# Attention outputs turned by transposes, their halves added by ScalarE and VectorE

**Trace summary.** The page is one execution under the profiler, slowest core; times in us unless marked ns, Lnnn a source line. Parts: engine busy times, 40 slices in busy tenths (PEclk is TensorE's granted clock), DMA queues, the critical chain, the costliest instruction groups (busy, mean ns, idle before and its releaser), DMA issues. The chain is left out here.

```text
span 2388.6 us, 28638 instructions
## 1 busy us (share of the span) xinstructions
PE 2307.2 (97%) x11648; PEld 1936.7 (81%) x11648; DVE 1069.0 (45%) x1433; ACT 896.6 (38%) x1420; POOL 265.9 (11%) x276
## 2 busy tenths in 40 slices
PE   7999999989999999999999989899999999999998
PEld 7886788878888678887777878777888888888887
DVE  4313388844432348883624233324334334443433
ACT  4222387843322258872434042313212222222232
POOL 0096200000029500000002110000000000000000
PEclk9999999999999999999999999999999999999999
DMA  5111000032311000003311110132111111114331
GB/s 195 36 54 35 1 1 1 1 115 99 114 54 53 18 1 1 1 1 124 141 38 53 36 45 18 62 107 88 53 53 53 37 51 53 53 39 182 103 126 71
DMA packets 104051, 141.35 MB, mean 59 GB/s; under 512 B 11574, under 2 KB 64998, under 8 KB 103942
## 3 DMA queue, kind: packets, MB, share of 16 engines
q1 hardware_dynamic: 103942, 139.84, 17.8%
HBM read 123.05 MB, written 16.78 MB: 59 GB/s over the span
## 5 line engine op out<-in xcount | busy, mean ns | idle before, releaser
L190 PE MATMUL ps<-w_hi,hT_hi 128*128 128x512 f32 (+1 forms) x1760 | 683.1, 388 | 15.6 <-PEq L89 6.0
L192 PE MATMUL ps<-w_hi,hT_lo 128*128 128x512 f32 (+1 forms) x1760 | 676.9, 385 | 0.0
L191 PE MATMUL ps<-w_lo,hT_hi 128*128 128x512 f32 (+1 forms) x1760 | 676.4, 384 | 0.0
L180 DVE TENSOR_TENSOR w_lo<-w_raw,w_hi 128x2048 fp32r<-128x2048 f32 x90 | 207.7, 2308 | 574.6 <-ACT w_hi L164 572.1
L190 PEld LDWEIGHTS ps<-w_hi,hT_hi 128*128 128x128 f32 x1760 | 334.6, 190 | 82.7 <-issue 11.7
L192 PEld LDWEIGHTS ps<-w_hi,hT_lo 128*128 128x128 f32 x1760 | 334.5, 190 | 64.9
L191 PEld LDWEIGHTS ps<-w_lo,hT_hi 128*128 128x128 f32 x1760 | 335.1, 190 | 63.9 <-issue 0.5
L164 ACT ACTIVATE w_hi<-w_raw 128x2048 fp32r<-128x2048 f32 x72 | 137.7, 1913 | 533.4 <-PE ps L192 533.4
L190 PE MATMUL ps<-hT_hi,w_hi 128*128 128x512 f32 x832 | 325.3, 391 | 5.0 <-DVE X L2352 2.7
L192 PE MATMUL ps<-hT_hi,w_lo 128*128 128x512 f32 x832 | 325.0, 391 | 0.0
L191 PE MATMUL ps<-hT_lo,w_hi 128*128 128x512 f32 x832 | 324.9, 391 | 0.0
(11 more groups left out here) (193 smaller groups left out, 2376.3 us busy)
## 6 DMA issues: line engine op xcount, KB each, us to landing
w_raw<-in_w_in SPq DMA_DIRECT2D x22, 1024.0 KB, 5.1
w_raw<-in_ffn_w_up SPq DMA_DIRECT2D x44, 512.0 KB, 5.1
w_raw<-in_ffn_w_down SPq DMA_DIRECT2D x22, 1024.0 KB, 4.9
x_mid<-X SPq DMA_DIRECT2D x24, 512.0 KB, 2.9
w_raw<-in_gla_w_in SPq DMA_DIRECT2D x12, 1024.0 KB, 5.3
X<-in_x SPq DMA_DIRECT2D x16, 512.0 KB, 7.0
w_raw<-in_w_out SPq DMA_DIRECT2D x8, 1024.0 KB, 6.5
X<-x_mid SPq DMA_DIRECT2D x16, 512.0 KB, 7.0
```

Of the source, the lines that this page charges most:

```text
L180: engine.tensor_tensor(self.p.w_lo[:, slot, 0:size], self.p.w_raw[:, slot, 0:size], plane(self.p.w_hi[:, slot, 0:size]), ALU.subtract).the ...
L190: nc.tensor.matmul(out, a_hi, b_hi, start=first, stop=False)
L191: nc.tensor.matmul(out, a_hi, b_lo, start=False, stop=False)
L192: return nc.tensor.matmul(out, a_lo, b_hi, start=False, stop=last)
```

**Timings so far.**

| what | before |
|---|---|
| busy: PE, DVE, ACT | 2307.2, 1069.0, 896.6 us |
| of 100 us inside the first attention (310 to 410): PE, DVE, ACT | 99.50, 87.44, 80.53 us |
| starts of four turns of an output pair (L938) | 372.68, 379.43, 385.74, 391.75 us |
| ScalarE's copy of the outputs, 128x256 (L1014), median | 375 ns |
| VectorE's remainder, 128x512 (L1082), median | 681 ns |
| VectorE's gating, 128x64 (L1097), median | 272 ns |

**Task.**

```python
def attend(qblk):
    sc = jnp.einsum('bqkgd,bskd->bkgqs', qblk, k).astype(jnp.float32) * scale
    p = jax.nn.softmax(sc, axis=-1).astype(v.dtype)
    return jnp.einsum('bkgqs,bskd->bqkgd', p, v)
...
y_b = gqa_axial_attention(q, k, v, q_norm_g[l], k_norm_g[l], tables) * jax.nn.silu(g_b)
```

**Modification.** The product with the stacked identities becomes two plain transposes of 128x128, which leave the two halves side by side in bank 6. At each odd tile from the fifth on, ScalarE, after its exponential, copies one half of each output to SBUF (`both`); VectorE waits for that copy, adds the other half from PSUM, waits for its own addition, and multiplies from SBUF instead of PSUM. The stacked identity and its semaphore go away.

```diff
--- before.py
+++ after.py
@@ -805,7 +805,7 @@
         self.nmx = prog.at("nmx", [P, 64], kb + 92)
         self.sm = prog.at("sm", [P, 64], kb + 92.25)
         self.inv = prog.at("inv", [P, 64], kb + 92.5)
-        self.pair_ident = prog.at("pair_ident", [P, HD], kb + 92.75)
+        self.both = prog.at("both", [P, 2, HD], prog.S + 0.25)
         self.PT_hi = prog.at("PT_hi", [P, 2, TT, 2 * P], 16, F32R)
         self.PT_lo = prog.at("PT_lo", [P, 2, TT, 2 * P], 48, F32R)
         self.PR = [prog.at(f"PR{i}", [P, SEQ], kb_) for i, kb_ in
@@ -821,7 +821,8 @@
         self.lo_done = prog.sem("head_lo_done")
         self.v_hi = prog.sem("v_hi")
         self.v_lo = prog.sem("v_lo")
-        self.ident_made = prog.sem("pair_ident_made")
+        self.added = prog.sem("o_added")
+        self.o_half = prog.sem("o_half")
         self.s_ready = prog.sem("s_ready")
         self.max_done = prog.sem("max_done")
         self.exp_done = prog.sem("exp_done")
@@ -849,10 +850,9 @@
 
         return PT[:, m // 2 % 2, 4 * half:4 * half + 4, m % 2 * P:(m % 2 + 1) * P]
 
-    def out_cols(self, g, j):
-
-        c = g % 2 * P + j * HD
-        return self.p.ps[:, 6, c:c + HD]
+    def out_parts(self, g):
+
+        return self.p.ps[:, 6, g % 2 * 2 * P:(g % 2 + 1) * 2 * P].rearrange("p (j s d) -> p j s d", j=2, s=2)
 
     def turns_head(self, n):
 
@@ -932,11 +932,9 @@
             if g >= 1:
                 pe.wait_ge(self.o_done, 2 * g)
             pe.wait_ge(self.lo_done, heads)
-            if g == 0:
-                pe.wait_ge(self.ident_made, 1)
             for j in range(2):
-                mm = nc.tensor.matmul(self.out_cols(g, j), self.OT[:, g % 2, j * P:(j + 1) * P], self.pair_ident[:],
-                                      start=True, stop=True)
+                c = (g % 2 * 2 + j) * P
+                mm = nc.tensor.transpose(prog.ps[:, 6, c:c + P], self.OT[:, g % 2, j * P:(j + 1) * P], prog.ident[:])
             mm.then_inc(self.o_ready, 1)
 
         def ya_src(t, k):
@@ -1012,6 +1010,12 @@
                 if g >= 2:
                     act.wait_ge(self.o_ready, g - 1)
                 nc.scalar.activation(self.OT[:, g % 2, :], prog.ps[:, 7, 0:256], ACT.Copy).then_inc(self.ot_taken, 1)
+            if n % 2 == 1 and n >= 5:
+                g = (n - 5) // 2
+                act.wait_ge(self.o_ready, g + 1)
+                if g:
+                    act.wait_ge(self.o_done, 2 * g)
+                nc.scalar.activation(self.both[:], self.out_parts(g)[:, :, 0, :], ACT.Copy).then_inc(self.o_half, 1)
             if n >= NT:
                 for g in range(2 * (n - NT), 2 * (n - NT) + 2):
                     self.ya.act(act, g)
@@ -1047,8 +1051,6 @@
 
     def dve_first(self, dve):
         prog, nc = self.p, self.p.nc
-        nc.vector.tensor_tensor(self.pair_ident[:], prog.ident[:, 0:HD], prog.ident[:, HD:P], ALU.add
-                                ).then_inc(self.ident_made, 1)
         for i in range(2 * KV):
             dve.wait_ge(self.hi_done, i + 1)
             nc.vector.tensor_tensor(self.KT_st[HD:P, i // 2, i % 2 * 512:(i % 2 + 1) * 512],
@@ -1090,11 +1092,15 @@
                 g = (n - 5) // 2
                 dve.wait_ge(self.o_ready, g + 1)
                 dve.wait_ge(self.inv_done, 2 * g + 2)
+                dve.wait_ge(self.o_half, g + 1)
+                nc.vector.tensor_tensor(self.both[:], self.out_parts(g)[:, :, 1, :], self.both[:], ALU.add
+                                        ).then_inc(self.added, 1)
+                dve.wait_ge(self.added, g + 1)
                 for j in range(2):
                     m = 2 * g + j
                     head, t = m // TT, m % TT
                     dst = G[:, t, head * HD:(head + 1) * HD]
-                    nc.vector.scalar_tensor_tensor(dst, self.out_cols(g, j), self.inv[:, m:m + 1], dst, ALU.mult,
+                    nc.vector.scalar_tensor_tensor(dst, self.both[:, j, :], self.inv[:, m:m + 1], dst, ALU.mult,
                                                    ALU.mult).then_inc(self.o_done, 1)
 
 
```

**Predicted.** It took TensorE as the bound in the score-tile loop, VectorE and ScalarE close behind. Longer pairs with a head turn gave +14 us over 14 heads, less 1 or 2: 2401 us, 8 in 10 between 2387 and 2411.

**Outcome.** The kernel now needs 0.82% more time.

| | median, us | runs |
|---|---|---|
| before | 2388.21 (2384.73 to 2390.41) | 6 |
| changed | 2407.64 (2403.04 to 2412.05) | 6 |

The changed kernel is slower by 19.4 us, ratio 1.0082 (95% interval 1.0068 to 1.0096). The profiled execution took 2412.05 us, the longest of the six, with a span of 2410.3 us.

A forecast was written before the change was run, and what follows sets the result against it.

The forecast's parts named there:

- The step that carried it: VectorE, waiting for ScalarE's copy behind the exponential, then adding and multiplying, starts its next row maximum some 0.8 us later.
- this loop: Late maximum delays exponential, output copy and ScalarE's head split; VectorE's head remainder then holds up the next maximum.
- A head: Four pairs of score tiles in the attention loop: from 25.5 to some 26.5 us.
- The pairs with a head turn: 28 pairs where half the next head's queries is turned: loop about 7.4 us against 6.4 to 6.75.
- The pairs without one: Pairs with no turn of the next head's queries: about 5.9 us against 6.0 to 6.3, a small gain.
- 14 heads that pay: Heads in the attention loop whose pairs lengthen: +14 us, less 1 or 2 for the last heads.
- TensorE as the bound: In the loop over 64 score tiles TensorE is nearly always busy and so the bound, VectorE and ScalarE close behind.
- its saving: TensorE's two transposes for the stacked products: 0.15 us per pair, 9.6 us over 2 x 32 pairs, if TensorE sets the pace.
- The way to the other side: About 2382 us if ScalarE's copy comes early, VectorE's delay stays within 0.75 us idle in plain pairs, and TensorE keeps pace.

**Why the prediction was right, and where it was not.**

**The main cause.** The change put an addition, and a wait for a copy that ScalarE makes only after its exponential, in front of VectorE's next row maximum. In pairs of tiles in which half of the next head's queries is turned as well (pairs with a head turn, two in a head), the time from VectorE's reciprocal to that maximum went from 0.44 us to 1.29 in the first and 1.16 in the second. The maximum starts a chain (exponential, outputs' copy and the next head's split on ScalarE, its remainder on VectorE, next maximum) that sets the pace there now. With the copy moved ahead of the exponential, and so without idle time at the wait, the kernel took 2396.49 us; with the addition left out and the wait kept 2395.70; with both 2407.64; with neither (the second half then not added) 2388.29, against 2389.31 before. Both terms are the cause.

The sum comes out in the trace. Four pairs, the work of a head, grew by 1.34 us. Before the change the chain had some 0.12 us to spare in a pair with a head turn, since the split then waited for TensorE's turn of the queries. The added times of both pairs less that, 0.85 + 0.72 - 0.24, make 1.33 us. With the addition alone it is 0.34 + 0.34 - 0.24 = 0.44, and 0.44 was measured; with the wait alone 0.54 + 0.38 - 0.24 = 0.68, and 0.69 was measured. So both together cost more (18.3 us against the same runs of the kernel before) than the 7.2 and 6.4 us of the kernels with one of them: what was to spare is used up once and not twice. 12 heads of the two attentions pay it, which gives the 16.1 us by which the attentions grew. The rest of the 18.3 or 19.4 us lies outside them and its cause is open; it also blurs the comparison of the single terms, for inside the attentions alone the addition costs 5.2 us and the wait 8.2.

**Right: direction and size.** 2401 us was forecast with a range of 2387 to 2411, and 2407.64 measured. The step that carried it held: the row maximum was to move by 0.8 us, and VectorE's time up to it grew by 0.85 and 0.72 in the two pairs; the delay was to run through exponential and head split, and TensorE now waits 0.43 and 0.30 us for the remainder of the head's queries before it turns an output pair. The prediction closed this loop without anything to spare in it; there were 0.12 us per pair. A head was to take 26.5 us; it took 26.85.

**Off: the sizes by kind of pair.** The pairs with a head turn were summed to about 7.4 us and took 7.06 and 7.34. The pairs without one were to gain, at about 5.9 us against 6.0 to 6.3; they took 6.44 and 6.01, which is no gain. So a head grew by 1.34 us and not by 1.0. The count was off the other way: the forecast had 14 heads that pay, but in the first head of each attention both head turns come before the first addition, and 12 pay. That two terms were off in opposite ways, with 12 to 13 us forecast and 16.1 measured inside the attentions, is luck in part; the other 3.3 us of the 19.4 lie outside the attentions, where nothing was forecast.

**Wrong: TensorE as the bound.** The prediction began with TensorE as the bound, because it was busy 99.50 of 100 us, and put 9.6 us on its saving if it set the pace. The saving was real and a little larger than thought (two transposes 0.14 us, estimated 0.22; the products 0.37). It bought nothing: with the transposes alone the kernel took 2388.29 us, ratio 0.9994 (0.9984 to 1.0003), pairs as before to 0.01 us; with the products put back into the slower kernel 2407.36. TensorE stood in a loop with VectorE (remainder of the probabilities, their transposes, values, scores, maximum, remainder) that just filled its time, and the turn of the outputs lies beside that loop, under VectorE's row maximum. From VectorE's remainders to TensorE's product with the values it took 1.74 us with the stacked products and 1.74 with the transposes; the saved time became waiting ahead of the next transposes of probabilities and among them.

The Trainium skill, Perfetto Trace Analysis, Identifying the Most-Contended Engine, advises to optimize the engine of highest occupancy first, but warns that for TensorE the busy share of its matmuls is not a good measure of how close it is to its limit (the roofline). The trace agrees with the warning: 99.50 of 100 us busy, and nothing gained by making one of its steps shorter.

The same page, Transposes, asks that a logical transpose be done by the transpose and not by a standard matmul. Here the transposes were the shorter ones, 0.14 against 0.37 us, but the product also added the two halves, and moving that addition to VectorE cost more than it saved.

**The way to the other side.** The prediction put it at 2382 us, if ScalarE's copy came early enough and TensorE kept the pace. The copy was made early, and the kernel still took 2396.49 us. Neither half of that road exists here: the addition costs by itself, and TensorE does not set the pace.

**What to carry to other kernels.**

Before taking an addition out of a matrix product and giving it to another engine, look at what stands behind it in that engine's queue, not at the engine's busy share. Before crediting a saving on an engine that is nearly 100% busy, find the loop that repeats from tile to tile and ask whether the shortened instruction lies in it or beside it. Where one engine must wait for another's small copy, its place in the other's order matters: here moving it ahead of the exponential gave back 11.1 of 18.3 us.

**What was not expected of the hardware.**

Two transposes of 128x128 that follow eight others held TensorE for 0.14 us (389.19 to 389.33), although each lasts 0.27 in the trace; from eight in a row, 0.87 us, one would have said 0.22. VectorE's multiplies of 128x64 took 283 ns (median) from SBUF and 272 from PSUM, so reading the sum from SBUF did not make them shorter.
